# Token rows of an expert block moved by indirect DMA instead of selection matmuls

## The chip, the cores and the metric

The kernel runs on one core of a Trainium2 chip. The metric is the device time of one execution in microseconds (us), as the median of several runs. Profiles are of a single execution.

## What is computed

A two-layer encoder trunk over 256 tokens of width 1024. Each layer has a mixer (a long convolution and a differential attention side by side) and a feed-forward part: dense in layer 0, eight experts with two chosen per token in layer 1. The change is in the experts:

```python
def moe_ffn(x, w_router, w_gate, w_up, w_down):
    ...
    top_val, top_idx = lax.top_k(logits, TOP_K)          # TOP_K = 2 of N_EXPERTS = 8
    top_w = jax.nn.softmax(top_val, axis=-1)
    ...
    xp = jnp.zeros((P, D), x.dtype).at[dest].set(xt[tok_s])      # slots in blocks of 128 rows, by expert
    ...
    def run(args):
        xb, e = args
        return swiglu(xb, w_gate[e], w_up[e], w_down[e])         # (silu(x @ gate) * (x @ up)) @ down

    yp = lax.map(run, (xp.reshape(n_blocks, MOE_BLOCK, D), block_e)).reshape(P, D)
    contrib = yp[dest] * w_s[:, None].astype(x.dtype)
    out = jnp.zeros((T, D), x.dtype).at[tok_s].add(contrib)
```

The output is `x + out`; D_MODEL is 1024, D_FF 2752, and all of it is float32.

## The kernel before

The weights are streamed. SyncE (SP) loads slabs of up to 1 MB into a ring of six raw slots; it issues the load of slab n when slab n - 6 has been split (`put`, L449). Each slab is split into a high and a low part of fp32r: ScalarE (ACT) copies the high part (`split`, L570), VectorE (DVE) subtracts it from the raw slab (L846). The parts go to three slots, so ScalarE splits slab n only when TensorE (PE) has used slab n - 3. TensorE forms each product from three matmuls (high by high, high by low, low by high; L1280 to L1282).

An expert block has 128 token slots and 36 slabs, numbered 0 to 35 here. Slabs 0 to 3 are half slabs of gate and up for the first 256 columns of the hidden width; then follow, in turn, two slabs of gate and up for the next 256 columns (`gate_up`) and one of rows of down (`down`), the last ones narrower. Between them `turn_act` transposes the activation on TensorE; ScalarE copies the high part (act_hi, L749) and VectorE subtracts (act_lo, L1163), and only then can `down` run. The sums of `down` stay in PSUM banks 4 and 5 to the end of the block. Each engine has a program of its own that runs through these steps in a fixed order, with semaphores between them. In this execution there are eight blocks, one per expert; the loop over them runs on every engine, with the number of blocks read from a register.

A block's tokens come and go through TensorE. `select` (L1177) writes a matrix psel with a one for each pair of token and slot. `gather` (L1526) multiplies the hidden rows, kept in SBUF as a high and a low part (hg_hi, hg_lo), with psel in 32 matmuls; the results, transposed already, are copied into hT_hi by ScalarE (L756) and into hT_lo by VectorE (L1170). It runs ahead of slab 34 of the block before. Ahead of slab 28, psel is transposed (pselT) and multiplied with the tokens' weights, which gives one weight per slot (wslot). Behind slab 3 of the next block `scatter` multiplies y, scaled by wslot and split into y_hi (ScalarE, L764) and y_lo (VectorE, L1185), with pselT in eight matmuls of 512 columns (L1535, L1536), and VectorE adds the four results to x in SBUF (`add_scattered`, L1194). For the first block two matmuls (L1599) put zeros where y is read. After the last block, SyncE stores x.

## Time and profile before

| | |
|---|---|
| median of 3 runs | 1517.38 us (1516.7 to 1520.31) |
| the profiled execution | 1518.55 us, with a span of 1516.5 us from the first instruction to the last |
| mean granted clock of TensorE | 0.98 of full speed |
| busy in the span: PE, DVE, ACT, POOL | 1438.7, 1186.3, 879.0, 41.5 us (95%, 78%, 58%, 3%) |
| expert stage | from about 704 us to 1506 us |
| moved by DMA | 372.06 MB, 2.72 MB of it on POOL's queue |

An instruction's row gives its line in the kernel, its engine, and the tiles that it writes and reads. Idle time in brackets stands ahead of the instruction, with what ended it. A matmul's own time overlaps that of the next one; the step from one start to the next tells what it costs. The DMA share is the mean busy share of 16 DMA engines.

### The profile page before, as it was taken

How to read it: one execution, taken by the hardware profiler on the slowest of the kernel's cores; microseconds unless marked ns; L12 is line 12 of the kernel's file. 1: busy time of each engine (PE TensorE's matmuls, PEld its weight loads, DVE VectorE, ACT ScalarE, POOL GpSimd, SP SyncE). 2: the span in 40 equal slices, each digit the busy share in tenths (PEclk: the TensorE clock that was granted, in tenths of full speed). 3: DMA queues.
4: the chain of work that ended last, by engine and by line, in shares of the span. 5: the costliest groups of instructions: out<-in, count | busy, mean ns of one | idle time of the engine just before them, and what ended most of it. 6: DMA issues, size and time to landing. Idle time of an engine off the chain costs nothing.

```text
span 1516.5 us, 19784 instructions
## 1 busy us (share of the span) xinstructions
PE 1438.7 (95%) x6848; PEld 1172.5 (77%) x6848; DVE 1186.3 (78%) x1249; ACT 879.0 (58%) x944; POOL 41.5 (3%) x53
## 2 busy tenths in 40 slices
PE   5999898999989999878999999999999999999997
PEld 3887677788867876767887887888878878888786
DVE  5978875545458887756988879989889798898896
ACT  4345644434443446334776767767677677676774
POOL 0020001000000110100000000000000000000000
PEclk9999999999999999996999999999999999999999
DMA  7453134755244342332989979989899798898993
GB/s 280 155 188 139 58 111 145 272 190 191 90 166 167 131 156 102 119 125 96 370 303 352 363 287 377 357 291 376 290 361 379 278 379 339 311 374 287 365 378 115
DMA packets 56673, 372.06 MB, mean 245 GB/s; under 512 B 6706, under 2 KB 7278, under 8 KB 16570
## 3 DMA queue, kind: packets, MB, share of 16 engines
q1 hardware_dynamic: 55914, 368.82, 65.3%
q0 software_dynamic: 720, 2.72, 0.7%
q8 instruction: 25, 0.41, 0.1%
q14 instruction: 14, 0.11, 0.0%
HBM read 370.47 MB, written 1.05 MB: 245 GB/s over the span
## 4 chain that ended last, share of the span: by engine, by line
PE 45%; DVE 10%; issue 6%; ACT 3%; DVEq 0%; POOLq 0%; ACTq 0%; POOL 0%
PE bank L1280 14%; PE bank L1282 13%; PE bank L1281 13%; DVE w_lo L846 4%; PE bank L1526 2%; ACT w_hi L570 2%; PE bank L1294 1%; DVE x L1194 1%; DVE ys L835 1%; DVE act_lo L1163 1%; ACT y_hi L764 1%; DVE tmp L835 1%; DVE stat L1059 0%; PE bank L1419 0%; DVE act L1157 0%
## 5 line engine op out<-in xcount | busy, mean ns | idle before, releaser
L846 DVE TENSOR_TENSOR w_lo<-raw,w_hi 128x2048 fp32r<-128x2048 f32 (+2 forms) x382 | 803.1, 2108 | 150.7 <-ACT w_hi L570 144.4
L570 ACT ACTIVATE w_hi<-raw 128x2048 fp32r<-128x2048 f32 (+2 forms) x382 | 674.1, 1769 | 191.5 <-PE bank L1282 191.1
L1280 PE MATMUL bank<-w_hi,hT_hi 128*128 128x512 f32 (+1 forms) x1232 | 491.4, 399 | 13.0 <-DVE w_lo L846 10.4
L1282 PE MATMUL bank<-w_hi,hT_lo 128*128 128x512 f32 (+1 forms) x1232 | 478.0, 388 | 0.0
L1281 PE MATMUL bank<-w_lo,hT_hi 128*128 128x512 f32 (+1 forms) x1232 | 477.6, 388 | 0.0
L1280 PEld LDWEIGHTS bank<-w_hi,hT_hi 128*128 128x128 f32 x1232 | 232.3, 189 | 67.6 <-DVE w_lo L846 11.5
L1282 PEld LDWEIGHTS bank<-w_hi,hT_lo 128*128 128x128 f32 x1232 | 232.2, 188 | 46.5
L1281 PEld LDWEIGHTS bank<-w_lo,hT_hi 128*128 128x128 f32 x1232 | 232.6, 189 | 42.5 <-issue 1.0
L1280 PE MATMUL bank<-w_hi,act_hi 128*128 128x512 f32 (+1 forms) x440 | 174.1, 396 | 6.3 <-DVE act_lo L1163 6.3
L1282 PE MATMUL bank<-w_hi,act_lo 128*128 128x512 f32 (+1 forms) x440 | 171.6, 390 | 0.0
L1281 PE MATMUL bank<-w_lo,act_hi 128*128 128x512 f32 (+1 forms) x440 | 171.3, 389 | 0.0
L749 ACT ACTIVATE act_hi<-bank 128x256 fp32r<-128x256 f32 (+1 forms) x99 | 40.5, 409 | 148.5 <-PE bank L1294 148.5
L1280 PEld LDWEIGHTS bank<-w_hi,act_hi 128*128 128x128 f32 (+1 forms) x440 | 82.5, 188 | 31.2 <-issue 10.4
L1282 PEld LDWEIGHTS bank<-w_hi,act_lo 128*128 128x128 f32 (+1 forms) x440 | 82.5, 188 | 17.6
L1281 PEld LDWEIGHTS bank<-w_lo,act_hi 128*128 128x128 f32 (+1 forms) x440 | 82.6, 188 | 16.1
L744 ACT ACTIVATE silu<-bank 128x256 f32<-128x256 f32 (+1 forms) x110 | 40.4, 378 | 82.4 <-PE bank L1282 82.4
L1163 DVE TENSOR_TENSOR act_lo<-bank,act_hi 128x256 fp32r<-128x256 f32 (+1 forms) x99 | 44.4, 449 | 35.7 <-ACT act_hi L749 35.7
L1280 PE MATMUL bank<-hT_hi,w_hi 128*128 128x256 f32 x192 | 55.6, 289 | 3.8 <-DVE w_lo L846 3.8
L1157 DVE TENSOR_TENSOR act<-silu,bank 128x256 f32<-128x256 f32 (+1 forms) x110 | 44.0, 409 | 17.7 <-ACT silu L744 17.7
L1282 PE MATMUL bank<-hT_hi,w_lo 128*128 128x256 f32 x192 | 55.0, 287 | 0.0
L1281 PE MATMUL bank<-hT_lo,w_hi 128*128 128x256 f32 x192 | 55.0, 286 | 0.0
L1280 PEld LDWEIGHTS bank<-hT_hi,w_hi 128*128 128x128 f32 x192 | 37.6, 196 | 6.9 <-issue 6.9
(210 smaller groups left out, 1060.1 us busy)
## 6 DMA issues: line engine op xcount, KB each, us to landing
raw<-in_moe SPq DMA_DIRECT2D x224, 1024.0 KB, 6.9
raw<-in_mix SPq DMA_DIRECT2D x56, 1024.0 KB, 5.0
raw<-in_dense SPq DMA_DIRECT2D x28, 1024.0 KB, 4.8
raw<-in_moe SPq DMA_DIRECT2D x42, 512.0 KB, 3.4
raw<-in_moe SPq DMA_DIRECT2D x16, 768.0 KB, 5.8
raw<-in_dense SPq DMA_DIRECT2D x5, 512.0 KB, 3.3
raw<-in_moe SPq DMA_DIRECT2D x8, 256.0 KB, 3.5
raw<-in_dense SPq DMA_DIRECT2D x2, 768.0 KB, 4.1
```

Of the source, the lines that this page charges most:

```text
L570: nc.scalar.activation(HI[:, split_slot, 0:width], RAW[:, raw_slot, 0:width], ACT.Copy)\
L744: ins = nc.scalar.activation(R["silu"][:, tb, 0:width], src, ACT.Silu)
L749: nc.scalar.activation(R["act_hi"][:, :, 0:tbs * P], PS[2][:, 0:2 * tbs * P].rearrange("p (k t) -> p k t", k=2), ACT.Copy).then_inc(act_hi ...
L764: ins = nc.scalar.activation(R["y_hi"][:, h * 512:(h + 1) * 512], PS[4 + h][:, :], ACT.Copy, scale=R["wslot"][:, 0:1])
L835: v.do(vec.tensor_tensor(dst, in0, in1, op), signal, value)
L846: vec.tensor_tensor(LO[:, split_slot, 0:width], RAW[:, raw_slot, 0:width], HI[:, split_slot, 0:width].bitcast(F32), ALU.subtract).then_inc ...
L1157: ins = vec.tensor_tensor(R["act"][:, tb, 0:width], R["silu"][:, tb, 0:width], PS[tb if layer == 0 else parity][:, width:2 * width], ALU.mult)
L1163: vec.tensor_tensor(R["act_lo"][:, :, 0:tbs * P], PS[2][:, 0:2 * tbs * P].rearrange("p (k t) -> p k t", k=2), R["act_hi"][:, :, 0:tbs * P] ...
L1280: mm(out_, l_hi, r_hi, start=start, stop=False)
L1281: mm(out_, l_hi, r_lo, start=False, stop=False)
L1282: return mm(out_, l_lo, r_hi, start=False, stop=stop)
L1526: ins = mm(PS[bk][:, k * P:(k + 1) * P], src[:, tb, kd * P:(kd + 1) * P], R["psel"][:, tb, :], start=tb == 0, stop=tb == 1)
```

## The change

The hidden rows are stored in a table in DRAM (`hidden`), and x is stored to the output rows ahead of the experts' loop, with 128 spare rows behind them. Per block, `pick_rows` multiplies psel with three columns (row number, one, weight), which gives for each slot its token row, whether it is used, and its weight. VectorE turns these into lists of rows: `rows_to_fetch` for the next block's rows, `rows_of_y` for the output rows, where unused slots point to the spare rows. GpSimd (POOL) fetches 128 rows of 4 KB by an indirect DMA (`fetch_rows`), and adds the 128 scaled rows of y to the output rows by an indirect DMA that accumulates (`add_rows`). TensorE transposes the fetched rows (`turn_rows`, ahead of slab 33), ScalarE and VectorE split them. The first block still uses the gather matmuls. The scatter matmuls, y_lo, the adds to x, pselT and the last store are gone; `select` has moved to behind the split of slab 9.

```diff
-                                   [("y_hi", [P, D], F32R), ("y_lo", [P, D], F32R),
-                                    ("psel", [P, TB, P], F32R), ("pselT", [P, TB, P], F32R)]]))
+                                   [("y", [P, D], F32), ("tokens", [P, D], F32), ("psel", [P, TB, P], F32R)]]))
...
+            ("unused", [P, 1], F32), ("from_row", [P, 1], I32), ("to_row", [P, 1], I32),
...
-        v.do(vec.tensor_copy(R["wcur"][:, :].unsqueeze(2), wts[:, :, 0:1]), wcur_ready, 1)
+        v.do(vec.tensor_copy(R["pick"][:, :, 2:3], wts[:, :, 0:1]), pick_ready, 1)
...
-        sp.wait_ge(scatter_added, 4 * nb + 4)
-        sp.dma_start(out.rearrange("(p t) d -> p t d", t=TB), X[:, :, :]).then_inc(sem("stored"), 16)
-        sp.wait_ge(sem("stored"), 16)
...
+        for i in range(2):
+            for tb in range(TB):
+                wait_drained(pool, 1, f"wo{i}", tb)
+        pool.wait_ge(sem("h_scaled"), TB)
+        pool.dma_start(hidden_d.rearrange("(p t) d -> p t d", t=TB), HG).then_inc(sem("hidden_stored"), 16)
+        pool.dma_start(out[0:T, :].rearrange("(p t) d -> p t d", t=TB), X[:, :, :]).then_inc(rows_added, 16)
+        pool.wait_ge(rows_added, 16)
+        pool.dma_start(out[T:ROWS, :], X[:, 0, :]).then_inc(rows_added, 16)
+
+        def fetch_rows(count):
+
+            pool.wait_ge(sem("hidden_stored"), 16)
+            pool.wait_ge(from_row_ready, count)
+            pool.indirect_dma_start(R["tokens"][:, :], None, hidden_d,
+                                    bass.IndirectOffsetOnAxis(ap=R["from_row"][:, :], axis=0)).then_inc(rows_fetched, 16)
+
+        def add_rows(count):
+
+            pool.wait_ge(sem("hidden_stored"), 16)
+            pool.wait_ge(y_ready, count)
+            pool.indirect_dma_start(out, bass.IndirectOffsetOnAxis(ap=R["to_row"][:, :], axis=0), R["y"][:, :], None,
+                                    compute_op=ALU.add).then_inc(rows_added, 16)
+
+        pool.wait_ge(sem("hidden_stored"), 16)
+        pool.wait_ge(rows_added, 32)
+        pool.wait_ge(sem("blocks_known"), 1)
+        nb = pool.value_load(R["nbi"][0:1, 0:1], min_val=NE, max_val=NBLK)
+        with pool.Fori(2, nb + 2) as count:
+            fetch_rows(count)
+            add_rows(count)
+        pool.wait_ge(rows_added, 16 * nb + 32)
...
+                    if isinstance(b, int):
+                        act.wait_ge(gathered, i + 1)
+                    else:
+                        act.wait_ge(rows_turned, 2 * b + i - 1)
...
-            def scaled_y_hi(n):
+            def scaled_y(b, n):
 
                 act.wait_ge(slab_used, n)
+                act.wait_ge(rows_added, 16 * b + 16)
                 for h in range(2):
-                    ins = nc.scalar.activation(R["y_hi"][:, h * 512:(h + 1) * 512], PS[4 + h][:, :], ACT.Copy,
+                    ins = nc.scalar.activation(R["y"][:, h * 512:(h + 1) * 512], PS[4 + h][:, :], ACT.Copy,
                                                scale=R["wslot"][:, 0:1])
-                ins.then_inc(y_hi_ready, 1)
+                ins.then_inc(y_ready, 1)
...
-                if is_moe:
-
-                    act.wait_ge(pselT_done, b + 1)
-                    nc.scalar.activation(R["pselT"][:, :, :].rearrange("p a b -> p (a b)"), PS[3][:, 0:TB * P], ACT.Copy)
-                    nc.scalar.activation(R["wslot"][:, 0:1], PS[3][:, 2 * P:2 * P + 1], ACT.Copy).then_inc(pselT_ready, 1)
...
-            def gather_lo(b):
+            def first_lo():
                 for i in range(2):
-                    dve.wait_ge(gathered, 4 * b + i + 3)
+                    dve.wait_ge(gathered, i + 3)
                     ins = vec.tensor_copy(HTL[:, 4 * i:4 * i + 4, 0:P],
-                                          PS[(3, 1)[i]][:, :].rearrange("p (k t) -> p k t", k=4))
+                                          PS[(2, 1)[i]][:, :].rearrange("p (k t) -> p k t", k=4))
                 ins.then_inc(g_lo_ready, 1)
+
+            def turned_rows_lo(b):
+                dve.wait_ge(g_hi_ready, b + 1)
+                for i in range(2):
+                    at = slice(4 * i, 4 * i + 4)
+                    ins = vec.tensor_tensor(HTL[:, at, 0:P], PS[6 + i][:, :].rearrange("p (k t) -> p k t", k=4),
+                                            HTH[:, at, 0:P].bitcast(F32), ALU.subtract)
+                ins.then_inc(g_lo_ready, 1)
+
+            def rows_of_y(b):
+
+                dve.wait_ge(rows_added, 16 * b + 32)
+                dve.wait_ge(picked, b + 1)
+                vec.tensor_scalar(R["unused"][:, :], PS[3][:, 1:2], R["moec"][:, ROW_AT + 3:ROW_AT + 4],
+                                  R["moec"][:, ROW_AT + 2:ROW_AT + 3], ALU.mult, ALU.add).then_inc(unused_ready, 1)
+                vec.tensor_copy(R["wslot"][:, :], PS[3][:, 2:3])
+                dve.wait_ge(unused_ready, b + 1)
+                vec.tensor_tensor(R["to_row"][:, :], R["unused"][:, :], PS[3][:, 0:1], ALU.add).then_inc(to_row_ready, 1)
+
+            def rows_to_fetch(b):
+
+                dve.wait_ge(picked, b + 1)
+                vec.tensor_copy(R["from_row"][:, :], PS[3][:, 0:1]).then_inc(from_row_ready, 1)
...
-                vec.tensor_copy(R["wcur"][:, :], R["wcol"][:, :, bass.ds(b, 1)].rearrange("p a b -> p (a b)"))\
-                   .then_inc(wcur_ready, 1)
-
-            def y_lo():
-                for h in range(2):
-                    ins = vec.scalar_tensor_tensor(out=R["y_lo"][:, h * 512:(h + 1) * 512], in0=PS[4 + h][:, :],
-                                                   scalar=R["wslot"][:, 0:1],
-                                                   in1=R["y_hi"][:, h * 512:(h + 1) * 512].bitcast(F32),
-                                                   op0=ALU.mult, op1=ALU.subtract)
-                ins.then_inc(y_ready, 1)
-
-            def add_scattered(b, i):
-                tb, cols = i // 2, slice((i % 2) * 512, (i % 2) * 512 + 512)
-                dve.wait_ge(scattered, 4 * b + i + 1)
-                vec.tensor_tensor(X[:, tb, cols], X[:, tb, cols], PS[SCATTER_BANKS[i]][:, :], ALU.add)\
-                   .then_inc(scatter_added, 1)
+                vec.tensor_copy(R["pick"][:, :, 2:3], R["wcol"][:, :, bass.ds(b, 1)]).then_inc(pick_ready, 1)
...
-                if is_moe:
-                    dve.wait_ge(y_hi_ready, b + 1)
-                    y_lo()
                 ffn_split(4, n0)
-                if is_moe:
-                    add_scattered(b, 0)
...
-                def chunk(p, q, parity, n0, adds=False):
+                def chunk(p, q, parity, n0):
 
                     turned_lo(q - 1)
                     ffn_split(p + 3, n0)
-                    if adds:
-                        add_scattered(b, 1)
                     mult(q, parity)
                     ffn_split(p + 4, n0)
-                    if adds:
-                        add_scattered(b, 2)
                     ffn_split(p + 5, n0)
-                    if adds:
-                        add_scattered(b, 3)
-
-                chunk(4, qb + 1, 1, n0, is_moe)
+
+                chunk(4, qb + 1, 1, n0)
+                if is_moe:
+                    rows_of_y(b)
+                    select(b + 1)
                 chunk(7, qb + 2, 0, n0)
+                if is_moe:
+                    rows_to_fetch(b + 1)
                 with dve.Fori(1, 4) as i:
                     n0i, qi = dve.snap(n0 + 6 * i), dve.snap(qb + 2 * i)
                     chunk(4, qi + 1, 1, n0i)
                     chunk(7, qi + 2, 0, n0i)
...
-                if is_moe:
-                    dve.wait_ge(pselT_done, b + 1)
-                    select(b + 1)
...
-                    gather_lo(b + 1)
+                    turned_rows_lo(b + 1)
...
-            def gather(b):
-
-                pe.wait_ge(psel_ready, b + 1)
-                for i, (src, bk) in enumerate(((R["hg_hi"], 6), (R["hg_hi"], 7), (R["hg_lo"], 3), (R["hg_lo"], 1))):
-                    if isinstance(b, int):
-
-                        pe.wait_ge(sem("hg_hi_ready") if i < 2 else sem("hg_lo_ready"), 1)
+            def gather():
+
+                pe.wait_ge(psel_ready, 1)
+                for i, (src, bk) in enumerate(((R["hg_hi"], 6), (R["hg_hi"], 7), (R["hg_lo"], 2), (R["hg_lo"], 1))):
+                    pe.wait_ge(sem("hg_hi_ready") if i < 2 else sem("hg_lo_ready"), 1)
                     for k in range(4):
                         kd = 4 * (i % 2) + k
                         for tb in range(TB):
...
                                      R["psel"][:, tb, :], start=tb == 0, stop=tb == 1)
                     ins.then_inc(gathered, 1)
 
-            def scatter(b):
-
-                pe.wait_ge(y_ready, b + 1)
-                for i, bk in enumerate(SCATTER_BANKS):
-                    tb, cols = i // 2, slice((i % 2) * 512, (i % 2) * 512 + 512)
-                    mm(PS[bk][:, :], R["pselT"][:, tb, :], R["y_hi"][:, cols], start=True, stop=False)
-                    mm(PS[bk][:, :], R["pselT"][:, tb, :], R["y_lo"][:, cols], start=False, stop=True)\
-                        .then_inc(scattered, 1)
+            def turn_rows(b):
+
+                pe.wait_ge(rows_fetched, 16 * b)
+                pe.wait_ge(g_lo_ready, b)
+                for i in range(2):
+                    for k in range(4):
+                        kd = 4 * i + k
+                        ins = turn(PS[6 + i][:, k * P:(k + 1) * P], R["tokens"][:, kd * P:(kd + 1) * P])
+                    ins.then_inc(rows_turned, 1)
+
+            def pick_rows(b):
+
+                pe.wait_ge(psel_ready, b + 1)
+                pe.wait_ge(pick_ready, b + 1)
+                if not isinstance(b, int):
+                    pe.wait_ge(to_row_ready, b)
+                for tb in range(TB):
+                    ins = mm(PS[3][:, 0:3], R["psel"][:, tb, :].bitcast(F32), R["pick"][:, tb, :],
+                             start=tb == 0, stop=tb == 1)
+                ins.then_inc(picked, 1)
...
-                if is_moe:
-                    scatter(b)
...
-                        if is_moe and start and j == 0:
-                            pe.wait_ge(scatter_added, 4 * b + 1)
...
                 pair(n0, qb, True)
+                if is_moe:
+                    pick_rows(b + 1)
                 with pe.Fori(1, 4) as i:
                     pair(pe.snap(n0 + 6 * i), pe.snap(qb + 2 * i), False)
-                if is_moe:
-
-                    pe.wait_ge(wcur_ready, b + 1)
-                    pe.wait_ge(scatter_added, 4 * b + 4)
-                    for tb in range(TB):
-                        turn(PS[3][:, tb * P:(tb + 1) * P], R["psel"][:, tb, :].bitcast(F32))
-                    for tb in range(TB):
-                        ins = mm(PS[3][:, 2 * P:2 * P + 1], R["psel"][:, tb, :].bitcast(F32), R["wcur"][:, tb:tb + 1],
-                                 start=tb == 0, stop=tb == 1)
-                    ins.then_inc(pselT_done, 1)
...
                 gate_up(n0 + 32, slot(32), 4, 4, TAIL, q + 1, 0)
+                if is_moe:
+                    turn_rows(b + 1)
                 down(n0 + 33, slot(33), q, False)
                 turn_act(q + 1, TAIL)
-                if is_moe:
-                    pe.wait_ge(pselT_ready, b + 1)
-                    gather(b + 1)
                 down(n0 + 34, slot(34), q + 1, False, tiles=((0, P),))
...
-                pe.wait_ge(psel_ready, 1)
-                for half in range(2):
-                    mm(PS[4 + half][:, :], R["pselT"][:, 0, :], HTH[:, 2 * half:2 * half + 2, :].rearrange("p a b -> p (a b)"),
-                       start=True, stop=True)
-                gather(0)
+                gather()
+                pick_rows(0)
...
-                scatter(nb)
```

## Rows read from the trace of the kernel before

**Rows 1.** Windows, one block of 100 us: busy us of PE, PEld, DVE, ACT, POOL; clock; DMA; GB/s.
```profile
900.00:1000.00 100.00, 98.89 (x467) 81.30 (x466) 87.15 (x69) 71.22 (x66) 0.00 (x0) 1.00 0.91 338
```
**Rows 2.** Chain of waits, router and block boundary: start us, us, what.
```profile
695.12 1.22 PE bank L1599 x2
...
898.94 0.23 PE bank L1281
...
899.62 3.52 PE bank L1526 x32
```
**Rows 3.** Chain of waits, 981 to 984.5 us, ahead of slab 28.
```profile
982.49 0.22 PE bank L1294 x2
982.71 0.34 PE bank L1574 x4
983.05 0.34 PE bank L1280
```
**Rows 4.** Timeline of PE at a block boundary: start us, us, instruction, idle before.
```profile
895.75 0.34 PE L1282 MATMUL bank<-w_hi,hT_lo 128*128 128x384 f32 x1
896.41 0.47 PE L1280 MATMUL bank<-w_hi,act_hi 128*128 128x512 f32 x1 [0.32 <-DVE act_lo L1163]
...
902.98 0.45 PE L1280 MATMUL bank<-w_hi,act_hi 128*128 128x512 f32 x1
...
911.44 0.39 PE L1282 MATMUL bank<-w_hi,hT_lo 128*128 128x512 f32 x1
...
914.18 0.50 PE L1280 MATMUL bank<-w_hi,hT_hi 128*128 128x512 f32 x1 [0.51 <-DVE w_lo L846]
...
929.00 0.47 PE L1280 MATMUL bank<-w_hi,act_hi 128*128 128x512 f32 x1 [0.28 <-DVE act_lo L1163]
```
**Rows 5.** Timeline of DVE at the same boundary.
```profile
900.07 0.42 DVE L1163 TENSOR_TENSOR act_lo<-bank,act_hi 128x256 fp32r<-128x256 f32 x1 [1.27 <-ACT act_hi L749]
...
911.84 2.29 DVE L846 TENSOR_TENSOR w_lo<-raw,w_hi 128x2048 fp32r<-128x2048 f32 x1 [0.39 <-ACT w_hi L570]
```
**Rows 6.** Groups of instructions by line and form, 700 to 1516 us.
```profile
L1194 DVE TENSOR_TENSOR x<-x,bank 128x512 f32<-128x512 f32 x36 | 24.3, 681 | 1.0 <-PE bank L1536 1.0
...
L1177 DVE TENSOR_SCALAR psel<-moec,pcol 128x128 fp32r<-128x128 f32 x16 | 3.8, 280 | 0.0
```
**Rows 7.** Timeline of ACT at the same boundary.
```profile
909.90 3.71 ACT L570 ACTIVATE w_hi<-raw 128x2048 fp32r<-128x2048 f32 x2
...
923.07 1.92 ACT L570 ACTIVATE w_hi<-raw 128x2048 fp32r<-128x2048 f32 x1 [0.53 <-PE bank L1282]
```
**Rows 8.** DMA issues by line: queue, count, KB each, median us to landing.
```profile
raw<-in_dense SPq DMA_DIRECT2D x28, 1024.0 KB, 4.8
...
decay<-in_decay POOLq DMA_DIRECT2D x1, 1024.0 KB, 12.7
...
wf<-in_wf POOLq DMA_DIRECT2D x1, 512.0 KB, 8.3
...
g_row<-in_nffn POOLq DMA_DIRECT2D x1, 512.0 KB, 4.4
```
**Rows 9.** Users of the tile raw: ns min/median/max of VectorE's split.
```profile
L846 DVE TENSOR_TENSOR w_lo<-raw,w_hi x382: 1214/2291/2299, 32.3 to 1505.4; 128x2048 fp32r<-128x2048 f32 x154, 128x1024 fp32r<-128x1024 f32 x28, 128x1536 fp32r<-128x1536 f32 x9
```
**Rows 10.** Landing of slab loads issued from 910 to 920, then from 250 to 280.
```profile
DMA to landing us min/median/max: 7.1/7.5/7.8
...
DMA to landing us min/median/max: 5.7/9.9/13.2
```
**Rows 11.** Timeline after the last slab.
```profile
1505.94 1.27 ACT L764 ACTIVATE y_hi<-bank,wslot 128x512 fp32r<-128x512 f32 x2 [0.53 <-PE bank L1282]
```
**Rows 12.** Windows without matmuls and behind them (columns as in rows 1).
```profile
645.00:647.00 2.00, 0.00 (x0) 0.00 (x0) 1.83 (x4) 0.59 (x2) 0.00 (x0) 1.00 0.71 246
...
1509.70:1511.20 1.50, 1.50 (x5) 0.85 (x3) 1.50 (x3) 0.00 (x0) 0.00 (x0) 0.56 0.00 0
704.00:707.50 3.50, 3.47 (x8) 2.83 (x9) 3.01 (x21) 0.51 (x1) 0.00 (x0) 0.50 0.02 5
```

More of the change, by code:

```diff
@@ L54 @@
 NBLK = NE + XTRA
+ROW_AT = 3 * P + 64 + 8
+ROWS = T + P
 FIRST = {("mix", 0): 0, ("ffn", 0): MIX_SLABS, ("mix", 1): MIX_SLABS + FFN_SLABS,
@@ L172, in trunk @@
 def trunk(nc, x_in, slabs, par_d, lamv_d, wf1_d, wf2_d, bf_d, wf3_d, hyb_d, nffn_d, wr_d,
-          cst_d, dft_d, decay_d, zt_d, moec_d, out):
+          cst_d, dft_d, decay_d, zt_d, moec_d, hidden_d, out):
     ctx = ExitStack()
@@ L227, in trunk @@
             ("pcol", [P, TB, NBLK + 1], F32), ("wcol", [P, TB, NBLK + 1], F32), ("tv", [P, 8, TB], F32),
-            ("nbf", [P, 16], F32), ("nbi", [P, 16], I32), ("nbe", [P, 16], I32), ("wcur", [P, TB], F32), ("wslot", [P, 1], F32),
+            ("nbf", [P, 16], F32), ("nbi", [P, 16], I32), ("nbe", [P, 16], I32), ("pick", [P, TB, 3], F32), ("wslot", [P, 1], F32),
+            ("unused", [P, 1], F32), ("from_row", [P, 1], I32), ("to_row", [P, 1], I32),
             ("prod", [P, 4, NE], F32)]
@@ L249, in trunk @@
     PS = [ctx.enter_context(nc.psum_tensor(f"bank{b}", [P, 512], F32)) for b in range(8)]
-    SCATTER_BANKS = (2, 6, 7, 3)
     raw_loaded = [sem(f"raw_loaded{s}") for s in range(RAW_SLOTS)]
@@ L259, in trunk @@
     turned, act_hi_ready, act_lo_ready = sem("act_turned"), sem("act_hi_ready"), sem("act_lo_ready")
-    y_hi_ready, y_ready = sem("y_hi_ready"), sem("y_ready")
+    y_ready, rows_added = sem("y_ready"), sem("rows_added")
     gathered, g_hi_ready, g_lo_ready = sem("gathered"), sem("g_hi_ready"), sem("g_lo_ready")
-    wcur_ready = sem("wcur_ready")
-    psel_ready, pselT_done, pselT_ready = sem("psel_ready"), sem("pselT_done"), sem("pselT_ready")
-    scattered, scatter_added = sem("scattered"), sem("scatter_added")
+    psel_ready, pick_ready, picked = sem("psel_ready"), sem("pick_ready"), sem("picked")
+    unused_ready, to_row_ready, from_row_ready = sem("unused_ready"), sem("to_row_ready"), sem("from_row_ready")
+    rows_fetched, rows_turned = sem("rows_fetched"), sem("rows_turned")
     class Steps:
@@ L328, in router @@
         v.do(vec.memset(R["wslot"][:, :], 0.0))
-        v.do(vec.memset(R["pselT"][:, :, :].bitcast(F32), 0.0))
+        v.do(vec.memset(R["pick"][:, :, 1:2], 1.0))
+        v.do(vec.tensor_copy(R["pick"][:, :, 0:1], R["moec"][:, ROW_AT:ROW_AT + TB].unsqueeze(2)), from_row_ready, 1)
         v.do(vec.memset(R["pcol"][:, :, NBLK:NBLK + 1], -1.0))
@@ L754, in gather_hi @@
                 for i in range(2):
-                    act.wait_ge(gathered, 4 * b + i + 1)
+                    if isinstance(b, int):
+                        act.wait_ge(gathered, i + 1)
+                    else:
+                        act.wait_ge(rows_turned, 2 * b + i - 1)
                     ins = nc.scalar.activation(HTH[:, 4 * i:4 * i + 4, 0:P],
@@ L775, in ffn_block @@
                 if is_moe:
-                    scaled_y_hi(n0)
+                    scaled_y(b, n0)
                 ffn_split(4, n0, r0)
@@ L824, in _ @@
                     ffn_block(b, True)
-                scaled_y_hi(FFN_SLABS * nb + first)
+                scaled_y(nb, FFN_SLABS * nb + first)
     @block.vector
@@ L1263, in _ @@
             else:
-                router(dve, v, tt, ts, stt, lambda: gather_lo(0))
+                router(dve, v, tt, ts, stt, first_lo)
                 nb = dve.value_load(R["nbi"][0:1, 0:1], min_val=NE, max_val=NBLK)
@@ L1267, in _ @@
                     ffn_block(b, True)
-                dve.wait_ge(y_hi_ready, nb + 1)
-                y_lo()
-                for i in range(4):
-                    add_scattered(nb, i)
     @block.tensor
@@ L1641, in constants @@
     moec[:, 3 * P + 64:3 * P + 72] = np.arange(NE)
+    moec[:, ROW_AT:ROW_AT + TB] = TB * np.arange(P)[:, None] + np.arange(TB)
+    moec[:, ROW_AT + 2] = T + np.arange(P)
+    moec[:, ROW_AT + 3] = -moec[:, ROW_AT + 2]
     zt = z.T.reshape(FE, P, TB).transpose(0, 2, 1).reshape(FE, T)
@@ L1710 @@
         aps[name] = nc.dram_tensor(f"in_{name}", value.shape, mybir.dt.from_np(value.dtype), kind="ExternalInput").ap()
-    out = nc.dram_tensor("out_x", (T, D), F32, kind="ExternalOutput").ap()
+    hidden = nc.dram_tensor("hidden", (T, D), F32, kind="Internal").ap()
+    out = nc.dram_tensor("out_x", (ROWS, D), F32, kind="ExternalOutput").ap()
     trunk(nc, aps["x"], {k: aps[k] for k in streamed}, aps["par"], aps["lamv"], aps["wf1"], aps["wf2"], aps["bf"],
           aps["wf3"], aps["hyb"], aps["nffn"], aps["wr"], aps["cst"], aps["dft"], aps["decay"], aps["zt"],
-          aps["moec"], out)
+          aps["moec"], hidden, out)
     result = run_bass_kernel_spmd(nc, [arrays], core_ids=[0])
-    return result.results[0]["out_x"].reshape(1, T, D)
+    return result.results[0]["out_x"][:T].reshape(1, T, D)
```

## The prediction

> **What bounds the kernel now.** I read the busy time by stretches first. The expert stage is eight blocks of 100 us, and in each TensorE is busy 98.9 us of 100 at full clock, VectorE 87.2, ScalarE 71.2, with a DMA share of 0.91 [rows 1]. So TensorE sets the time, and the others have slack on average. Averages hide the boundary between two blocks, which the chain of waits shows: it runs through the 32 gather matmuls (3.52 us [rows 2]) and then, for the first full slab, through ScalarE and VectorE. No scatter matmul is on it. So I expect the gather's time to be worth something and the scatter's little, and I follow the boundary instruction by instruction in the timelines of TensorE, ScalarE and VectorE.
>
> **What leaves TensorE.** Gather: 3.52 us; in its place eight transposes at 0.11 us, since two cost 0.22 [rows 3], so 0.88. Scatter: 8 matmuls of 512 columns at 0.23 us each (the step of such matmuls [rows 2]), 1.83 us. The transposes and the weight product ahead of slab 28: 0.22 + 0.34, and the matmul behind them 0.34 instead of 0.23, together 0.67; `pick_rows` keeps the four passes of the product, 0.34 + 0.11 = 0.45 [rows 3]. Sum: 3.52 - 0.88 + 1.83 + 0.22 = 4.69 us of TensorE per block. What of it is time?
>
> *Tail of a block.* The eight transposes come to stand ahead of slab 33. Slab 32's last matmul starts at 895.75, slab 33 at 896.41, where it waited for act_lo [rows 4]. With the transposes: 895.75 + 0.23 + 0.88 + 0.11 = 896.97, 0.56 later; the rest fills that wait. The gather has so far hidden a round trip: the turned tail of act is copied by ScalarE and subtracted by VectorE (from 900.07, 0.42 us [rows 5]), while TensorE gathered until slab 34 at 902.98 [rows 4]. Without it TensorE waits for act_lo: 900.07 + 0.42 + 0.56 + 0.05 (a handover) = 901.10. Gain 902.98 - 901.10 = 1.88 us, of 3.52. What is late next is hT for the next block: ScalarE's two copies, then VectorE's two subtractions, which I price as the adds of a PSUM bank to an SBUF tile, 0.68 us each [rows 6]. By my count they end about when slabs 34 and 35 have run, so they cost nothing; were each 0.3 us longer, 0.6 us per block.
>
> *Head of a block.* Here the 1.83 us of scatter are worth nothing. Slab 4 (914.18) waits for VectorE's split (911.84, 2.29 us), that for ScalarE's (909.90, two in 3.71), that for the scaling of y ahead of it, and that for the copy of slab 3, whose slot slab 0 frees [rows 4, 5, 7]. All of this stays. The scatter lay beside it: slab 3's last matmul starts at 911.44 [rows 4], 0.23 later the scatter began and left about 0.5 us idle. Now TensorE is idle from 911.83 (911.44 and its 0.39 us) to 914.18, 2.35 us. VectorE loses two y_lo and four adds per block (0.68 us each [rows 6], y_lo taken alike), about 4.1 us, at a place where it was full; but TensorE's next wait after slab 4 is one of 0.28 us, before slab 9 at 929.00 [rows 4], so that is all the relief could buy. The six small operations of `rows_of_y` and `select` now stand before act_lo there: 1.2 us, at most 1.7 (six at the 0.28 of a selection [rows 6]). Split 9 can end at 923.07 + 1.92 + 2.29 = 927.3 [rows 5, 7]; with 1.2 and 0.42 that is 928.9, against 929.00. No change.
>
> *The wait that is new.* In block b VectorE waits in `rows_of_y` for the accumulating DMA of the block before. Behind it stand `select`, act_lo and all later splits, so a late DMA stops TensorE one for one. y is ready when the split behind it starts, 909.9 [rows 7]; VectorE comes at 927.3. Of these 17.4 us I take 0.8 for waking POOL and for the issue (an estimate), which leaves 16.6 for the landing. No row has an indirect or an accumulating DMA. Bounds: on POOL's queue 512 KB landed after 4.4 and 8.3 us, 1 MB, behind others, after 12.7 [rows 8]. The sum reads and writes 512 KB in DRAM, so I take 8.3 to 12.7, hidden with some 4 us left. It can't cost less than nothing; if it ran at half the rate of the 1 MB load it would land after 25. The fetch is issued some 70 us before its rows are turned and is hidden even at 25.
>
> What speaks against the change here: while POOL's loads were issued, and everywhere else, no slab split on VectorE took over 2.30 us (the median is 2.29 [rows 9]), so neither disturbed the other visibly. The Trainium skill, SBUF — State Buffer, section A bandwidth-pool intuition, says that the descriptors of a DMA issued from GpSimd aren't written while VectorE runs in a two-port mode. By that rule the sum would land one VectorE operation later, 2.3 us, still inside the margin, which raises the chance of the slower case a little.
>
> *Transfers.* In the expert stage a slab lands 7.1 to 7.8 us after its issue [rows 10]. Slab 10 is issued when slab 4 is split (911.84 + 2.29), lands by 921.9, and ScalarE reads it after slab 9, not before 925.0 [rows 5, 7]: at least 3.1 us to spare. What do 512 KB of fetch and the sum add? At most what the parameter loads of layer 1 added: 1.8 MB on POOL's queue took slabs beside them from 4.8 [rows 8] to 13.2 us [rows 10], 4.7 us per MB, so 2.4 for the fetch and 4.7 for the sum. At least nothing. I take 1.2 and 2.4, the middle, as neither is as large or as broken up: if they meet, 0.5 us over, if not, hidden. The sum holds nothing for it; the high end costs 1 to 4 us per block.
>
> *Start and end.* The zeroing matmuls (1.22 us on the chain [rows 2]) go, `pick_rows` runs beside VectorE's `first_lo`: gain 1.1. POOL's 2.5 MB of stores fall into the router, where the slabs' queue rests. At the end the scaling of y starts at 1505.94 and takes 1.27 [rows 11], and y_lo, scatter, adds and store followed until 1516.5. Now: 1507.2, 0.8, and 4.4 to 8.3 (quiet queues: 6), so 1514. Gain 2.5, between 0 and 4; I take 2.0.
>
> **Sum.** 8 x (1.88 + 0.22) = 16.8; with 1.1 and 2.0, 19.9 us. The profiled execution took 1518.55 (its span 1516.5), so 1498.65; it lies 1.17 above the median of the runs, so 1497.5 on their scale. I say 1498.
>
> **The rivals.**
> 1. *TensorE's saving counts in full*: 4.69 x 8 + 3.1 = 40.6, so 1477. For it: 98.9% busy. Against it: the two places above, where ScalarE and VectorE hold the path. 0.06.
> 2. *The clock or late slabs take part of it back.* A stretch of 2.0 us without a matmul, from 645.0, left the granted clock at 1.00; after the gap of 2.80 us at the end it fell to 0.56, on the way from the 2.4 to the 1.2 GHz level [rows 12]. The new gap of 2.35 lies between; the sum holds nothing for it. At the lower level eight matmuls took 3.5 us from 704.0 [rows 12], instead of 8 x 0.23 = 1.8: 1.7 us each time, 7 us in half the blocks, 14 in all: 1505 to 1512. Slabs 1 us late in each block give 1506. [...] Chance 0.17.
> 3. *No change that can be measured*: both together, or the sum 2.3 us late in each block: 1513 to 1522. 0.12.
> 4. *Slower: the accumulating DMA lands too late.* Seven blocks wait for it. It costs from 16.6 us after the issue; at 16.6 + 19.9/7 = 19.4 the gain is gone, and at 25 the kernel takes 1498 + 7 x 8.4 = 1557. For it: DMA queues busy 0.91 of the time, a read and a write for each row, indices read at the issue. Against it: no load of POOL's in [rows 8] came near 16.6. 0.20.
>
> **How the numbers follow.** The forecast (1491 to 1505) has 0.45. Within 0.3% of 1517.4 (1513 to 1522) a time can't be told from no change. Faster: 0.45 + 0.06 + 0.17 = 0.68; same 0.12; slower 0.20. The range goes from 1486 (a third of the way from the forecast's edge to rival 1) to 1526 (the first part of rival 4), which leaves out some 0.04 below and 0.16 above.
>
> **What the profile after would show.** Right: blocks of 97.9 us; about 1 us of idle TensorE ahead of slab 34, released by act_lo; some 2.3 us ahead of slab 4, released by w_lo; VectorE near 83 us per block; landings of slabs up to 10 us and no wait of ScalarE for one. Wrong: VectorE idle in front of the first operation of `rows_of_y`, released by a DMA (rival 4); a granted clock under 1.00 in the blocks, or the splits waiting for raw slabs (rival 2); no idle time ahead of slab 4 (rival 1). The weakest terms are the landing of the sum and the clock after the gap.

## The result, and where the time went

The changed kernel takes 1509.67 us (median of 5 runs, 1504.48 to 1510.82), the kernel before 1517.31 beside it: ratio 0.994, 95% interval 0.992 to 0.9961. So the change is faster, by 0.6% where 1.3% was forecast, and the time lies in the stretch of rival 2 (1505 to 1512). The profiled execution took 1509.67, with a span of 1507.8.

Three instants split both spans alike: the router's product of `sel`, the first slab of block 0 (both come in both kernels), and the last matmul of block 7. TensorE's timeline of before (start us, us, instruction, idle before and its releaser):

```profile
691.69 2.30 PE L1468 MATMUL bank<-sel,moec 128*128 128x8 f32 x10 [2.33 <-DVE sel L835]
...
704.03 0.79 PE L1280 MATMUL bank<-w_hi,hT_hi 128*128 128x512 f32 x1 [0.97 <-DVE hT_lo L1170]
...
1505.51 0.39 PE L1282 MATMUL bank<-w_hi,act_lo 64*128 64x512 f32 x1
```

The timeline of the changed kernel, with one block boundary and the first and last slab 34 between (it answers to [rows 4, 5, 7, 11]):

```profile
693.67 2.31 PE L1491 MATMUL bank<-sel,moec 128*128 128x8 f32 x10 [2.33 <-DVE sel L863]
...
705.16 0.79 PE L1303 MATMUL bank<-w_hi,hT_hi 128*128 128x512 f32 x1 [0.21 <-DVE hT_lo L1198]
...
800.70 0.47 PE L1303 MATMUL bank<-w_hi,act_hi 128*128 128x512 f32 x1 [1.02 <-DVE act_lo L1191]
...
894.56 1.03 PE L1317 MATMUL bank<-ident,tokens 128*128 128x128 f32 x8
895.35 0.47 PE L1303 MATMUL bank<-w_hi,act_hi 128*128 128x512 f32 x1
...
899.61 0.47 PE L1303 MATMUL bank<-w_hi,act_hi 128*128 128x512 f32 x1 [1.02 <-DVE act_lo L1191]
...
906.53 3.70 ACT L599 ACTIVATE w_hi<-raw 128x2048 fp32r<-128x2048 f32 x2
...
908.47 2.29 DVE L874 TENSOR_TENSOR w_lo<-raw,w_hi 128x2048 fp32r<-128x2048 f32 x1 [1.72 <-ACT w_hi L599]
...
910.82 0.61 PE L1303 MATMUL bank<-w_hi,hT_hi 128*128 128x512 f32 x1 [2.33 <-DVE w_lo L874]
911.23 0.63 PE L1304 MATMUL bank<-w_lo,hT_hi 128*128 128x512 f32 x1
...
925.33 0.27 DVE L1214 TENSOR_SCALAR unused<-bank,moec 128x1 f32<-128x1 f32 x1
...
929.60 0.50 PE L1568 MATMUL bank<-pick,psel 128*128 128x3 f32 x4
...
1493.31 0.47 PE L1303 MATMUL bank<-w_hi,act_hi 128*128 128x512 f32 x1 [1.02 <-DVE act_lo L1191]
...
1496.13 0.39 PE L1305 MATMUL bank<-w_hi,act_lo 64*128 64x512 f32 x1
...
1496.64 1.26 ACT L797 ACTIVATE y<-bank,wslot 128x512 f32<-128x512 f32 x2 [0.60 <-PE bank L1305]
1498.70 1.59 POOL L572 DMA_INDIRECT out_x<-y,to_row  x1 [68.04 <-ACT y L797]
```

| part of the span | before | after | difference | forecast |
|---|---|---|---|---|
| up to the product of `sel` | 691.69 | 693.67 | +1.98 | 0 |
| from there to block 0's first slab | 12.34 | 11.49 | -0.85 | -1.1 |
| the eight blocks, to the last matmul | 801.48 | 790.97 | -10.51 | -16.8 |
| from there to the end of the span | 10.99 | 11.67 | +0.68 | -2.0 |

Both forecast waits are there: 1.02 us ahead of slab 34 (899.61), 2.33 ahead of slab 4 (910.82). But behind the second, matmuls start 0.41 us apart instead of 0.23. The windows show it: first a whole 100 us (to hold against [rows 1]), then the 4 us from the end of that wait in the first, the second and the last of blocks 1 to 7 (all seven have 0.57):

```profile
900.00:1000.00 100.00, 96.64 (x436) 78.67 (x434) 85.04 (x68) 71.73 (x64) 2.58 (x2) 0.98 0.93 352
...
811.92:815.92 4.00, 4.00 (x11) 3.15 (x12) 4.00 (x3) 1.49 (x1) 0.00 (x0) 0.57 1.04 352
910.82:914.82 4.00, 4.00 (x11) 3.12 (x12) 4.00 (x3) 1.49 (x1) 0.00 (x0) 0.57 1.02 339
...
1405.61:1409.61 4.00, 4.00 (x11) 3.14 (x12) 4.00 (x3) 1.48 (x1) 0.00 (x0) 0.57 1.03 333
```

The granted clock falls from the 2.4 to the 1.2 GHz level in every block but block 0, where the wait is 0.76 us. Slab 34 starts at 800.70 in block 0 and at 1493.31 in block 7, so a block takes 692.61 / 7 = 98.94 us, and not 97.9; before, the starts of slab 34 lie 99.95 us apart. The small operation at 925.33 starts with no wait ahead of it: the add has landed, and rival 4 is out. The transfers, by issue (count, median us to landing), then the landing of the slabs issued from 910 to 920 (min/median/max) and the users of raw (ns min/median/max), which answer to [rows 8 to 10]:

```profile
tokens<-hidden,from_row POOLq DMA_INDIRECT x8, 8.2
out_x<-y,to_row POOLq DMA_INDIRECT x8, 10.7
```
```profile
DMA to landing us min/median/max: 9.7/9.8/10.0
```
```profile
L874 DVE TENSOR_TENSOR w_lo<-raw,w_hi x382: 1212/2291/2311, 31.6 to 1496.1; 128x2048 fp32r<-128x2048 f32 x154, 128x1024 fp32r<-128x1024 f32 x28, 128x1536 fp32r<-128x1536 f32 x9
```

Slabs beside the add land 2.3 us later than before (9.8 against 7.5), inside their slack, and VectorE's splits are as long as they were.

### The profile page after: what moved, and what is told of

It is laid out like the page before. It is cut to its first block, busy times and chain, and to the rows that moved or that the text cites. A ratio compares the mean times of both kernels' runs of the same rounds, so it can differ in the third digit from the quotient of the medians.

```text
span 1507.8 us, 19220 instructions
## 1 busy us (share of the span) xinstructions
PE 1410.8 (94%) x6570; PEld 1146.2 (76%) x6570; DVE 1157.4 (77%) x1228; ACT 875.9 (58%) x928; POOL 63.4 (4%) x72
## 4 chain that ended last, share of the span: by engine, by line
PE 55%; DVE 5%; ACT 2%; issue 1%; POOL 0%; ACTq 0%; DVEq 0%; POOLq 0%
PE bank L1303 18%; PE bank L1305 17%; PE bank L1304 17%; PE bank L1317 2%; DVE w_lo L874 2%; DVE ys L863 1%; ACT w_hi L599 1%; ACT y L797 1%; DVE tmp L863 1%; PE bank L1547 0%; PE bank L1442 0%; DVE stat L1087 0%; DVE act_lo L1191 0%; PE bank L1568 0%; ACT act_hi L778 0%
```

## The experiments

Theory after the result: the clock falls behind the wait of 2.33 us, and this takes back about half of what the blocks gain. Rivals: late slabs or the add take it back; the forecast gains are not there. In the table, "block" is the mean over blocks 1 to 7 from the starts of slab 34 or slab 4, "falls" counts the blocks 1 to 7 with a clock under 1.00 behind the wait for slab 4. Block, wait and falls are those of the one profiled execution. The medians were not taken side by side (the kernel before took 1517.31 to 1520.23 beside them), so times are compared by the ratios.

| run | median us | ratio to before, 95% | block us | wait ahead of slab 4 | falls |
|---|---|---|---|---|---|
| the whole change | 1509.67 | 0.994, 0.992 to 0.9961 | 98.94 | 2.33 | 7 |
| e1_fill | 1499.78 | 0.9864, 0.9842 to 0.9885 | 97.34 | 0.53 | 0 |
| e10_fill3 | 1498.42 | 0.9869, 0.985 to 0.9887 | 97.34 | 1.65 | 0 |
| e11_fill1 | 1509.14 | 0.993, 0.9906 to 0.9953 | 98.93 | 2.10 | 7 |
| e2_no_add | 1504.45 | 0.9904, 0.9884 to 0.9925 | 99.00 | 2.33 | 7 |
| e4_fetch_alone | 1508.57 | 0.9933, 0.9915 to 0.995 | 98.47 | 0.45 | 0 |
| e5_add_alone | 1517.18 | 0.9986, 0.9973 to 0.9999 | 99.58 | 2.33 | 1 |
| e8_fill_tail | 1509.53 | 0.9934, 0.9915 to 0.9953 | 98.93 | 2.34 | 7 |
| e9_turn_alone | 1505.89 | 0.991, 0.9889 to 0.9931 | 98.35 | 2.30 | 6 |
| e3_y_later | 1496.19 | 0.9842, 0.9821 to 0.9863 | 96.94 | 1.60 | 0 |
| e6_turn_later | 1494.25 | 0.9834, 0.9821 to 0.9847 | 96.77 | 1.60 | 0 |
| e7_rows_later | 1487.91 | 0.9787, 0.9772 to 0.9802 | 96.19 | 1.60 | 0 |
| e12_halves | 1489.7 | 0.981, 0.9793 to 0.9826 | 96.00 | none | 0 |

**Filling the wait: eight, three and one matmul.**

```diff
                 for part in range(4):
                     gate_up(n0 + part, slot(part), 2 * part, 2, CHUNK, qb, 0, None if is_moe else "fht")
+                if is_moe:
+                    for _ in range(8):     # e10_fill3: 3, e11_fill1: 1
+                        mm(PS[7][:, :], HTH[:, 0, 0:P], HTH[:, 0:4, 0:P], start=True, stop=True)
```

> The changed kernel with eight more matmuls of 512 columns, whose result nobody reads, put on TensorE behind slab 3 of each block, so that it is busy in the 2.33 us in which it now waits for slab 4's low part. Theory (the clock that falls behind this gap takes back a part of each block's gain): granted clock 1.00 in the twelve matmuls of slab 4, a block period of 97.2 to 97.9 us instead of 98.91, and a time of 1498 to 1503 us although TensorE is given more work. Rival 1 (slabs that land late beside the indirect transfers, or VectorE's order, take it back): slab 4 runs faster but the next slab waits as much longer, period over 98.6, 1507 to 1511 us. Rival 2 (eight matmuls are work on the path): slower than the changed kernel, over 1512 us.

> The changed kernel with three instead of eight unread matmuls behind slab 3: they cover about 0.7 us of the 2.33, so that TensorE still waits some 1.6 us for slab 4, as with y later, while every other engine's order is the changed kernel's. Theory (behind 1.6 us the clock does not fall, whatever has shortened the wait): no fall in any block, period 97.2 to 97.5 us, 1497 to 1503 us. Rival (with y later it was the new order on ScalarE that kept the clock, not the shorter wait): falls as in the changed kernel, period 98.9, 1506 to 1511 us.

> The changed kernel with one unread matmul behind slab 3, which leaves a wait of about 2.1 us ahead of slab 4. Theory (between 1.6 us, behind which no fall was seen, and 2.33 us, behind which 7 of 7, 7 of 7, 6 of 7 and 1 of 7 were, the clock falls in some blocks of an execution): 2 to 6 falls, 1500 to 1508 us. Rival (a fixed length under 2.1 us decides): a fall in all seven blocks, 1506 to 1511 us; (a fixed length over it): none, 1497 to 1503 us.

Eight matmuls of added work make the kernel faster: 0.9864 of the time before instead of 0.994, 9.9 us by the medians. TensorE's timeline with eight, then with three, then with one:

```profile
909.40 1.98 PE L1585 MATMUL bank<-hT_hi 128*128 128x512 f32 x8
911.90 0.50 PE L1303 MATMUL bank<-w_hi,hT_hi 128*128 128x512 f32 x1 [0.53 <-DVE w_lo L874]
```
```profile
909.48 0.50 PE L1303 MATMUL bank<-w_hi,hT_hi 128*128 128x512 f32 x1 [1.65 <-DVE w_lo L874]
```
```profile
912.03 0.50 PE L1303 MATMUL bank<-w_hi,hT_hi 128*128 128x512 f32 x1 [2.10 <-DVE w_lo L874]
```

and the windows behind the wait, of three and of one:

```profile
909.48:913.48 4.00, 4.00 (x18) 3.29 (x19) 4.00 (x3) 2.23 (x3) 0.00 (x0) 1.00 1.02 334
```
```profile
912.03:916.03 4.00, 4.00 (x11) 3.17 (x12) 4.00 (x3) 1.50 (x1) 0.00 (x0) 0.57 1.03 349
```

Slab 4 comes no sooner with the filling; it runs at the full clock. With 1.65 us of wait left no block loses it, with 2.10 all seven do, at 98.93 - 97.34 = 1.59 us each. The theory held twice; of the third run I had expected falls in some blocks only, and its numbers are those of the first rival there (that a fixed length decides is not shown by them, see below).

**The add left out.**

> The changed kernel with the accumulating DMA left out: a 256-byte store of one row goes in its place, so the expert outputs are not added to the output rows. Theory (in the blocks the add lies beside other work and costs nothing): the block period stays within 0.15 us of 98.91, and only the end shortens, from 11.3 us behind the last matmul to 4 to 6 us: 1502 to 1505 us. Rival (the add's traffic delays slabs or the small operations that wait for it): a period under 98.3 us and a time of 1495 to 1500 us.

The block stays at 99.00 us: beside the blocks' work the add is free. The slabs issued from 908 to 918 here land after 6.9 us (median) and the block is no shorter, so late slabs are out as a cause:

```profile
DMA to landing us min/median/max: 6.9/6.9/7.2
```

Only the end shortens: 6.9 us from the last matmul to the end of the span instead of 11.7, where 4 to 6 was expected.

**Each half alone.** In the fetch alone, the scatter by matmuls stays, and the fetch's row product stands beside the weight product; in the add alone, the gather by matmuls stays.

```diff
 # e4_fetch_alone, on the kernel before
+                if is_moe:
+                    turn_rows(b + 1)
                 down(n0 + 33, slot(33), q, False)
                 turn_act(q + 1, TAIL)
-                if is_moe:
-                    pe.wait_ge(pselT_ready, b + 1)
-                    gather(b + 1)
 # e5_add_alone, on the changed kernel
-                if is_moe:
-                    turn_rows(b + 1)
                 down(n0 + 33, slot(33), q, False)
                 turn_act(q + 1, TAIL)
+                if is_moe:
+                    gather(b + 1)
```

> The kernel before with the fetch alone: token rows come by indirect DMA and eight transposes instead of the gather's 32 matmuls; the scatter by matmuls, its four adds into x and the plain store at the end stay. Theory (the half of the change at the block's tail gives its 1.88 us, and the scatter's matmuls keep TensorE busy ahead of slab 4, so no clock is lost there): period 98.0 to 98.4 us, clock 1.00, 1502 to 1506 us, which is faster than the whole change. Rival 1 (the tail's gain is smaller than the sum had it, and the whole change owes its gain to the head): 1510 to 1516 us. Rival 2 (the fetch comes late or disturbs slabs): no faster than before.

> The changed kernel with the add alone: the expert outputs go out by the indirect accumulating DMA, and the token rows of each block come by the gather's 32 matmuls behind slab 33 as before the change. The runs so far: whole change about -8 to -10 us, fetch alone -11.3, and with TensorE kept busy in the gap about -20. Theory (the head is where the clock is lost; the two halves add up): the wait ahead of slab 4 is 2.3 us and the clock falls behind it in each block from the second, period 99.9 to 100.7 us, and the end is 1 to 3 us longer, so 1516 to 1525 us, no faster than before. Rival (the loss belongs to the fetch or to both transfers together): clock 1.00 behind the wait and a gain like that of the head with TensorE kept busy, 1506 to 1511 us.

The fetch alone gives 99.95 - 98.47 = 1.48 us a block, with no fall, and about as much time as the whole change; its median lies 2.6 us over the theory's range and under the rival's. The add alone was the surprise, although its time lies in the theory's range: the same 2.33 us stand in every block from the second, and the clock falls in one of blocks 1 to 7 (and in block 0, behind 1.77 us). Its four blocks from 815.79 to 1213.02 without one take 397.23 / 4 = 99.31 us each; the one with a fall, to 1313.95, takes 100.93, 1.62 more. Windows of the add alone, 4 us from the end of the wait:

```profile
1113.73:1117.73 4.00, 4.00 (x18) 3.28 (x19) 4.00 (x3) 2.21 (x3) 0.00 (x0) 1.00 1.01 324
1213.02:1217.02 4.00, 4.00 (x12) 3.21 (x13) 4.00 (x3) 1.49 (x1) 0.00 (x0) 0.66 0.98 317
```

The theory that 2.33 us of wait drop the clock is thus too simple. What the add alone lacks is the 1.02 us of wait ahead of slab 34, which the gather fills. Two runs asked whether it takes both.

**The first wait filled.**

```diff
 # e8_fill_tail
                 turn_act(q + 1, TAIL)
+                if is_moe:
+                    for _ in range(8):
+                        mm(PS[1][:, 0:2 * P], R["psel"][:, 0, :], ...)
 # e9_turn_alone: turn_rows(b + 1) moved from ahead of down(n0 + 33, ...) to this place
```

> The changed kernel with eight matmuls of 256 columns, whose result nobody reads, put on TensorE behind the last turned activations of each block, so that it is busy in the 1.02 us in which it waits for their low part ahead of slab 34; the 2.33 us ahead of slab 4 stay as they are. With the add alone the same 2.33 us stood in each block and the granted clock stayed at 1.00; there the gather filled the wait ahead of slab 34. Theory (it takes both waits of a block, one behind the other, for the clock to fall): the clock stays at 1.00 behind the 2.33 us although nothing is changed there, period 97.2 to 97.6 us as with the gap at slab 4 filled, 1498 to 1503 us. Rival (the 2.33 us alone drop the clock when the indirect fetch is in the program too): clock 0.5 behind them, period 98.9, 1508 to 1511 us.

> The changed kernel with only its eight transposes of the fetched rows moved from ahead of slab 33 to behind the last turned activations; y stays ahead of slab 4's high part. Theory (the transposes both leave the path and fill the first of the two waits, so that the clock stays): the wait ahead of slab 34 is 0.3 us or less, the 2.33 us ahead of slab 4 stay, clock 1.00, period 96.4 to 96.9 us, 1492 to 1497 us. Rival (the clock falls behind the 2.33 us alone): only the transposes' 0.8 us a block, period 98.1, 1502 to 1505 us.

Both went the rival's way: 0.07 and 0.15 us are left of the wait ahead of slab 34, and the clock falls as before, in 7 and 6 blocks. The first wait is not needed for the fall. The seven blocks of the second run, 4 us from the end of each wait:

```profile
808.35:812.35 4.00, 4.00 (x11) 3.15 (x12) 4.00 (x3) 1.48 (x1) 0.00 (x0) 0.57 1.03 331
906.90:910.90 4.00, 4.00 (x11) 3.17 (x12) 4.00 (x3) 1.48 (x1) 0.00 (x0) 0.63 1.03 340
1005.47:1009.47 4.00, 4.00 (x12) 3.13 (x13) 4.00 (x3) 1.49 (x1) 0.00 (x0) 0.68 1.03 333
1104.08:1108.08 4.00, 4.00 (x19) 3.29 (x20) 4.00 (x3) 2.23 (x3) 0.00 (x0) 1.00 1.02 327
1201.20:1205.20 4.00, 4.00 (x11) 3.12 (x12) 4.00 (x3) 1.49 (x1) 0.00 (x0) 0.57 1.01 333
1299.85:1303.85 4.00, 4.00 (x11) 3.13 (x12) 4.00 (x3) 1.49 (x1) 0.00 (x0) 0.57 1.01 330
1398.42:1402.42 4.00, 4.00 (x11) 3.19 (x12) 4.00 (x3) 1.49 (x1) 0.00 (x0) 0.63 1.03 337
```

The fall moves: the first matmul at the slow step starts 0.56, 1.07 and 1.52 us behind the wait's end, then there is none in a block, then it is at 0.00, 0.57 and 1.03. So the moment of the fall does not belong to the wait; it drifts against the blocks. The first slow matmuls (808.91, 907.97, 1006.99; then 1201.20, 1300.42, 1399.45) start 99.0 to 99.2 us apart, while the waits end 98.55 to 98.65 us apart. The blocks of the whole change, of the run without the add, of the tail filled and of the single matmul take 98.93 to 99.00 us, close to that spacing, and there the fall meets the wait in all seven blocks; the blocks of the add alone take 99.31. So each 7 of 7 may be one coincidence met seven times, and the 1 of 7 another. That fits these six kernels, but a change of the block's length was not tried by itself. The block without a fall takes 97.12 us (1104.08 to 1201.20), 1.43 to 1.53 less than the five with one.

One wait ahead of the experts, 2.27 us before a transposition of `gates`, is the same in all 14 kernels profiled here, and it is in no loop. The clock fell behind it in 11 of the 14 executions; it stayed in the kernel before, with the add alone and with the tail filled. Timeline and window of 4 us from the end of the wait, before and then in the changed kernel:

```profile
647.17 1.06 PE L1294 MATMUL bank<-ident,gates 128*128 128x128 f32 x8 [2.27 <-DVE gates L835]
647.17:651.17 4.00, 4.00 (x22) 3.44 (x23) 2.75 (x5) 2.89 (x3) 0.00 (x0) 1.00 0.00 0
```
```profile
644.44 1.59 PE L1317 MATMUL bank<-ident,gates 128*128 128x128 f32 x8 [2.27 <-DVE gates L863]
644.44:648.44 4.00, 4.00 (x15) 3.48 (x16) 2.44 (x4) 2.97 (x3) 0.00 (x0) 0.57 0.00 0
```

So a wait of this length has either outcome, with the same work of TensorE ahead of it.

**Versions that shorten the wait.** ScalarE's scaling of y stands ahead of slab 4's copy; these runs move it, then what is next.

```diff
 # e3_y_later
-                if is_moe:
-                    scaled_y(b, n0)
                 ffn_split(4, n0, r0)
                 ffn_split(5, n0, r0)
                 silu(qb, n0 + 3, 0)
+                if is_moe:
+                    scaled_y(b, n0)
 # e6_turn_later: also turn_rows as in e9_turn_alone
 # e7_rows_later: also rows_of_y behind chunk(7, ...); it reads a copy of the picked row
 # e12_halves: also slab 4's copy, subtraction and matmuls in two halves
```

> The changed kernel with ScalarE's scaling of the block's result (y, two operations, 1.25 us) put behind slab 5's high part and the silu instead of ahead of slab 4's high part. Theory: slab 4's high part then starts when slab 1 frees its place (905.8 instead of 906.53 in the stretch read), so the gap ahead of slab 4 goes from 2.33 to about 1.6 us, which is under the gaps behind which the clock fell; period 96.5 to 97.4 us, 1490 to 1498 us. The add is issued about 4.5 us later and should land just when its small operations want it. Rival 1 (the clock falls behind 1.6 us as well): only the 0.75 us of each block, 1503 to 1505 us. Rival 2 (the add lands too late for the small operations on VectorE and holds the slabs behind them): no gain or a loss, 1508 us and over.

> The kernel of the run with y later, and the eight transposes of the fetched rows moved from ahead of slab 33 to behind the last turned activations, where TensorE waits 1.02 us for their low part ahead of slab 34. Theory (the transposes are on the path only because they lie ahead of slab 33; behind it they fill that wait, which is where the gather lay before the change): the gap ahead of slab 34 falls to 0.2 to 0.3 us and each block is 0.7 to 0.9 us shorter, period 96.0 to 96.3 us, 1488 to 1491 us if the start and end stay. Rival (VectorE is the bound there, or the copies of the turned rows come later by as much and hold the next block's slab 0): period over 96.7 us, same time as with y later.

> The kernel of the run before this one (y later, transposes behind the activations), and the three small operations that wait for the landed add moved on VectorE from behind slab 9's low part to behind slab 12's, with the picked rows kept in a copy of their own meanwhile. Theory (with y later the add lands just as they want it, some blocks 0.2 to 0.7 us late): no wait for the DMA on VectorE, the period even at its lowest value in all blocks, 0.1 to 0.3 us a block under that run, 1 to 3 us in all: 1487 to 1490 us. Rival (the wait is not on the path): within 1 us of that run.

> The fastest kernel so far (y later, transposes and small operations later) with slab 4 split in two halves: ScalarE, VectorE and TensorE each begin with the first half's 1024 columns when it is ready. Theory (the 1.60 us ahead of slab 4 are the two whole-slab splits one behind the other): the wait ahead of slab 4 falls under 0.4 us, but VectorE's product and slab 5's low part now come last, with a wait of about 1.2 us ahead of slab 5, so 0.3 to 0.6 us a block: period 95.6 to 95.9 us, 1483 to 1486 us. Rival (all of it goes over to slab 5): the wait stays 1.6 us in sum, 1487 to 1489 us.

y later gives what the theory said (1.60 us of wait, no fall). Its add is issued later and in most blocks now lands 0.2 to 0.7 us after the small operations could have started. Its timeline: POOL's issue of the add in a block, VectorE's first small operation, and POOL's last issue:

```profile
907.56 2.30 POOL L572 DMA_INDIRECT out_x<-y,to_row  x1 [74.72 <-ACT y L797]
...
919.12 0.28 DVE L1214 TENSOR_SCALAR unused<-bank,moec 128x1 f32<-128x1 f32 x1 [0.20 <-DMA out_x<-y,to_row]
...
1482.73 1.59 POOL L572 DMA_INDIRECT out_x<-y,to_row  x1 [68.03 <-ACT y L797]
```

Moving the transposes as well gave only 96.94 - 96.77 = 0.17 us a block (its rival's side). Ahead of slab 33 TensorE then waits 0.33 us for act_lo again, so of their 0.79 us only 0.46 could be gained, and the wait for the add grows from a mean of 0.25 us to 0.41 (blocks 1 to 7). The wait for the add is not the whole reason: with the transposes alone moved there is none, and the blocks with a fall take 98.59 us, only 0.35 less. Moving the small operations behind slab 12 took the wait away and gave 0.58, more than the 0.1 to 0.3 expected. The result, 1487.91 us, is the fastest here: 2.1% under the kernel before. Halving slab 4 gave 0.19 us a block and no time that can be told: TensorE then waits 1.07 to 1.14 us for slab 5, about the 1.2 of the theory, but the gain stays under the theory's 0.3 to 0.6, and the time is nearer to the rival's.

## Why the prediction came out at half its size

- **Tail of a block: right.** From slab 33 to slab 34 a block took 902.98 - 896.41 = 6.57 us before [rows 4] and takes 4.26 now, 2.31 less; the transposes cost 894.56 to 895.35, 0.79, of which 0.32 fills the wait that slab 33 had [rows 4]. 2.31 - 0.47 = 1.84 against 1.88. The wait for act_lo is 1.02 us where about 1 was read off. The fetch alone has 1.48: it keeps the old products and adds one of 0.36 us.
- **Head of a block: right in the place, short in size.** From slab 34 to slab 4 nothing changes (11.20 us before, 11.21 now), and the idle time is 2.33 where 2.35 was forecast. Behind slab 4 the forecast had 0.22; the add alone shows 99.95 - 99.31 = 0.64, of which 0.28 is the wait ahead of slab 9 [rows 4] that is gone: "No change" was wrong there, to the good.
- **The clock after the gap: the step that failed.** The sum put a fall of the clock at nothing ("the sum holds nothing for it"). Without falls the eight blocks take 707.07 to 1487.46 = 780.39 us (with eight matmuls in the wait), 21.1 under before; with them 790.97. So the clock takes 10.6 us, half of the gain of the blocks. Rival 2 had the mechanism, the loss (1.7 us a fall; measured 1.43 to 1.62) and the time, with a chance of 0.17. I read the 2.0 us of [rows 12] as evidence that a wait of 2.35 is likely harmless. That wait is 2.27 us long (644.90 to 647.17, more than the window shows), and the row was luck: behind the same wait the clock fell in 11 of 14 executions. One wait met once shows one outcome. The Trainium skill, TensorE: Matmul & The Clock Gate, section HAM oscillation — how this bites in real kernels, tells of a loop that loses the clock in every turn behind waits longer than those here; the trace has this loss behind a shorter wait, in 7 of 7 blocks of the whole change but in only 1 of 7 of the add alone.
- **The wait that is new, and the transfers: right.** The add lands 10.7 us after its issue, inside the 8.3 to 12.7 taken, the fetch after 8.2; without the add a block is no shorter. The 0.8 us taken for waking POOL and the issue had no row behind it: 0.8 us pass until POOL begins, and the issue takes 1.59 more.
- **End: mis-sized.** Forecast 2.0 less; measured 0.68 more. The scaling (1.26) and the 0.8 us until POOL issues are as counted; the issue itself takes 1.59, and the span ends 9.1 us after its start, where 4.4 to 8.3 was allowed. With a 256-byte store in its place the end is 4.8 us shorter.
- **Start: right** (0.85 against 1.1); the 1.98 us ahead of it are the execution's own: the product of `sel` starts anywhere from 689.81 (the fetch alone) to 695.59 (eight matmuls), and this last kernel has the same work up to there.

Sum: -19.9 - 4.3 (blocks) + 10.6 (clock) + 2.7 (end) + 0.25 + 1.98 (start) = -8.7 us, the difference of the spans.

## What to carry to other kernels

Work taken off an engine may have been the cover of a wait: ask what the wait that it leaves bare does in every turn of the loop, and where TensorE is the bound, price a fall of the clock (here about 1.5 us) for each turn, not the idle time alone. A wait of about 2 us that left the clock alone once, or in one kernel, is no proof that it will in the next. If a change in two halves yields little, run each half by itself and the whole with the bare wait filled; a few matmuls that nobody reads tell in one run whether the clock is the cause (three did here, one did not suffice). Then shorten the wait at its source, here by moving one ScalarE operation behind the copies that TensorE waits for.

## What the hardware showed that was not expected

- Waits of 1.58 to 1.66 us ahead of slab 4 had no fall behind them in 28 blocks (four runs); waits of 2.10 to 2.35 had one in 34 of 35 blocks of the whole change and of four runs that kept the fetch, but in only 1 of 7 with the add alone, which also has one behind a wait of 1.77. Length alone does not decide in that stretch: the wait of 2.27 us ahead of the experts had either outcome. What does is open; the drift of the moment against the blocks fits.
- POOL's issue of the add takes 1.59 us at the end, with VectorE at rest, and 2.29 to 2.31 in the blocks with y later, where 2.1 us of it lie beside VectorE's splits (907.56 and 1482.73 above). Some overlap alone does not show: in the changed kernel 0.55 to 0.64 us of it lie beside a split, and it takes 1.58 to 1.64. The Trainium skill, SBUF — State Buffer, section A bandwidth-pool intuition that's wrong (but worth ruling out), has descriptors from GpSimd held up while VectorE runs in a two-port mode. No run here shows whether the splits are in one; the delay is 0.7 us, not the whole operation of 2.3 that the prediction took, and no run separates it from other causes.
